# Weight pieces split in thirds between the steps of a forgetting-attention pair

**Trace summary.** How to read it: one execution, slowest core, us unless ns; L and a number is a source line. 1 busy time by engine, 2 the same in 40 slices (tenths; PEclk the granted TensorE clock), 3 DMA queues, 4 the chain that set the end, 5 groups by cost and what they waited for, 6 DMA issues and landing times.

```text
span 1423.7 us, 21486 instructions
## 1 busy us (share of the span) xinstructions
PE 1325.5 (93%) x8862; PEld 1191.2 (84%) x8862; DVE 897.9 (63%) x1293; ACT 681.9 (48%) x971; POOL 149.8 (11%) x234
## 2 busy tenths in 40 slices
PE   5999999999998998999999799799999789899997
PEld 5987899878997886799998677699999666799997
DVE  4456478878557544655544666667767587676665
ACT  4344455535435534544333555544454476444443
POOL 7000030032000000020000221000000060000000
PEclk9999999999999999899999899899999899999999
DMA  8531355513644435365566423256665322266662
GB/s 276 178 119 62 121 178 178 178 60 119 222 159 139 176 119 148 93 203 178 178 183 203 148 73 121 74 151 191 190 193 183 115 90 75 87 183 190 184 189 72
DMA packets 207167, 212.67 MB, mean 149 GB/s; under 512 B 7393, under 2 KB 153779, under 8 KB 207072
## 3 DMA queue, kind: packets, MB, share of 16 engines
q1 hardware_dynamic: 204288, 206.25, 45.6%
q0 software_dynamic: 2480, 4.02, 0.9%
q10 hardware_dynamic: 304, 1.05, 0.2%
HBM read 210.25 MB, written 1.05 MB: 148 GB/s over the span
## 4 chain that ended last, share of the span: by engine, by line
PE 67%; DVE 6%; ACT 4%; issue 1%; POOL 0%; DVEq 0%; ACTq 0%
PE psum_a L459 8%; PE psum_b L459 8%; PE psum_a L461 8%; PE psum_a L460 8%; PE psum_b L461 8%; PE psum_b L460 8%; PE psum_c L459 4%; PE psum_c L460 4%; PE psum_c L461 4%; PE psum_c L577 2%; DVE w_lo L449 1%; PE psum_c L2221 1%; ACT w_hi L439 1%; PE psum_c L2191 1%; ACT mla_prob L2869 1%
## 5 line engine op out<-in xcount | busy, mean ns | idle before, releaser
L449 DVE TENSOR_TENSOR w_lo<-raw,w_hi 128x2048 fp32r<-128x2048 f32 (+4 forms) x228 | 438.1, 1957 | 77.2 <-ACT w_hi L439 76.3
L439 ACT ACTIVATE w_hi<-raw 128x2048 fp32r<-128x2048 f32 (+4 forms) x233 | 372.4, 1633 | 28.4 <-PE psum_b L461 13.8
L459 PE MATMUL psum_a<-x_hi,w_hi 128*128 128x256 f32 x752 | 215.2, 286 | 4.7 <-DVE w_lo L449 4.7
L459 PE MATMUL psum_b<-x_hi,w_hi 128*128 128x256 f32 x752 | 214.8, 286 | 0.8 <-issue 0.8
L460 PE MATMUL psum_a<-x_lo,w_hi 128*128 128x256 f32 x752 | 214.0, 285 | 0.0
L461 PE MATMUL psum_a<-x_hi,w_lo 128*128 128x256 f32 x752 | 213.9, 284 | 0.0
L461 PE MATMUL psum_b<-x_hi,w_lo 128*128 128x256 f32 x752 | 213.8, 284 | 0.0
L460 PE MATMUL psum_b<-x_lo,w_hi 128*128 128x256 f32 x752 | 213.7, 284 | 0.0
L459 PEld LDWEIGHTS psum_a<-x_hi,w_hi 128*128 128x128 f32 x752 | 145.9, 194 | 6.3 <-DVE w_lo L449 5.1
L459 PEld LDWEIGHTS psum_b<-x_hi,w_hi 128*128 128x128 f32 x752 | 145.6, 194 | 2.3 <-issue 0.9
L460 PEld LDWEIGHTS psum_a<-x_lo,w_hi 128*128 128x128 f32 x752 | 145.8, 194 | 1.4
(11 more groups left out here) (488 smaller groups left out, 2497.3 us busy)
## 6 DMA issues: line engine op xcount, KB each, us to landing
raw<-in_ffn_w_up_dram SPq DMA_DIRECT2D x88, 512.0 KB, 5.1
raw<-in_w_in_dram SPq DMA_DIRECT2D x40, 1024.0 KB, 5.7
raw<-in_w_gu_dram SPq DMA_DIRECT2D x44, 512.0 KB, 5.2
raw<-in_ffn_w_down_dram SPq DMA_DIRECT2D x44, 512.0 KB, 3.7
raw<-in_w_down_dram SPq DMA_DIRECT2D x22, 512.0 KB, 5.8
raw<-in_w_br_ssm_dram SPq DMA_DIRECT2D x8, 1024.0 KB, 5.1
raw<-in_w_xkv_dram SPq DMA_DIRECT2D x8, 1024.0 KB, 5.9
raw<-in_w_out_dram SPq DMA_DIRECT2D x8, 1024.0 KB, 5.1
```

Of the source, the lines that this page charges most:

```text
L439: act.activation(k.w_hi[:, s, 0:size], k.raw[:, s, 0:size], ACT.Copy).then_inc(*k.rounded.at(*key))
L449: dve.tensor_tensor(k.w_lo[:, s, 0:size], k.raw[:, s, 0:size], k.w_hi[:, s, 0:size].bitcast(F32), ALU.subtract).then_inc(*k.split.at(*key))
L459: pe.matmul(out_ap, l[0], r[0], start=start, stop=False, skip_group_check=True)
```

**Old kernel.**

| what | value |
|---|---|
| median of 3 runs | 1429.99 us (1428.25 to 1430.64) |
| the profiled execution, its own time | 1425.4 us |
| its span in the profile | 1423.7 us |
| TensorE matmul busy | 1325.5 us (93%) |
| VectorE busy | 897.9 us (63%) |
| ScalarE busy | 681.9 us (48%) |
| chain that ended last, by engine | PE 67%, DVE 6%, ACT 4% |
| VectorE's splits (L449) | 228, 438.1 us |
| DMA, mean | 149 GB/s |

**Task.**

```python
def fox_mixer(p, b_f, q_gain, k_gain):
    q, k, v, f = jnp.split(p, [MIX_WIDTH, 2 * MIX_WIDTH, 3 * MIX_WIDTH], axis=-1)
    q = rmsnorm(to_heads(q, N_MIX_HEADS), q_gain) * HEAD_DIM ** -0.5
    k = rmsnorm(to_heads(k, N_MIX_HEADS), k_gain)
    log_f = jax.nn.log_sigmoid(f.astype(jnp.float32) + b_f.astype(jnp.float32))
    cum = lax.cumsum(log_f, axis=1).transpose(0, 2, 1)
    return from_heads(causal_block_attention(q, k, to_heads(v, N_MIX_HEADS), cum))
...
        logits = jnp.einsum('bhqd,bhkd->bhqk', qc, k).astype(jnp.float32)
        if log_decay is not None:
            logits = logits + args[2][..., None] - log_decay[:, :, None, :]
...
        p = jax.nn.softmax(logits, axis=-1).astype(v.dtype)
        return jnp.einsum('bhqk,bhkd->bhqd', p, v)
...
        x = x + jnp.concatenate([o_mix, o_mem], axis=-1) @ w_out[i]
```

**Patch.** In `dve_fox` the second of pair 2's two pieces, and the pieces of pairs 3, 4, 5 and 7, are no longer split by one instruction each but by three, each on a third of the columns, placed at different steps of the pair. The first third waits for the rounded piece, the last one signals that the piece is split. In pair 3 the copy of the rows of `fu2` also moves behind the copies of the probabilities and keys. The helper `dve_split_third` stood further down in the file and moves up.

```diff
--- before.py
+++ after.py
@@ -449,6 +449,20 @@
         dve.tensor_tensor(k.w_lo[:, s, 0:size], k.raw[:, s, 0:size], k.w_hi[:, s, 0:size].bitcast(F32),
                           ALU.subtract).then_inc(*k.split.at(*key))
     k.dve_split_at += n
+
+
+def dve_split_third(k, j):
+
+    dve, s = k.nc.vector, k.dve_split_at % SLOTS
+    key, parts = k.pieces[k.dve_split_at]
+    n = parts[0][1] * parts[0][2]
+    at = slice(n * j // 3, n * (j + 1) // 3)
+    if j == 0:
+        dve.wait_ge(*k.rounded.by(*key))
+    t = dve.tensor_tensor(k.w_lo[:, s, at], k.raw[:, s, at], k.w_hi[:, s, at].bitcast(F32), ALU.subtract)
+    if j == 2:
+        t.then_inc(*k.split.at(*key))
+        k.dve_split_at += 1
 
 
 
@@ -2439,30 +2453,39 @@
     dve_fox_peaks(k, 2)
     dve_fox_normalize(k, 2)
     dve_fox_sums(k, "fu1")
-    dve_split(k, 2)
+    dve_split(k, 1)
     dve_fox_turn_prob(k, 2)
     dve_fox_turn(k, 3)
+    dve_split_third(k, 0)
     dve_fox_out(k, 2)
+    dve_split_third(k, 1)
+    dve_split_third(k, 2)
     dve_fox_peaks(k, 3)
     dve_fox_normalize(k, 3)
-    dve_split(k, 1)
-    dve_fox_rows(k, "fu2")
+    dve_split_third(k, 0)
+    dve_split_third(k, 1)
     dve_fox_turn_prob(k, 3)
     dve_fox_turn(k, 4)
+    dve_fox_rows(k, "fu2")
     dve_fox_out(k, 3)
+    dve_split_third(k, 2)
     dve_fox_peaks(k, 4)
     dve_fox_normalize(k, 4)
     dve_fox_sums(k, "fu2")
-    dve_split(k, 1)
+    dve_split_third(k, 0)
     dve_fox_turn_prob(k, 4)
     dve_fox_turn(k, 5)
+    dve_split_third(k, 1)
+    dve_split_third(k, 2)
     dve_fox_values(k, "fv0", k.fv, 512)
     dve_fox_out(k, 4)
     dve_fox_peaks(k, 5)
     dve_fox_normalize(k, 5)
-    dve_split(k, 1)
+    dve_split_third(k, 0)
     dve_fox_turn_prob(k, 5)
     dve_fox_turn(k, 6)
+    dve_split_third(k, 1)
+    dve_split_third(k, 2)
     dve_fox_out(k, 5)
     dve_fox_peaks(k, 6)
     dve_fox_normalize(k, 6)
```

More of the change, by code:

```diff
@@ L2483, in pool_fox @@
         pool_fox_rows(k, unit)
[L2490 to L2501, removed]
 def lat_squares(k, m, at, n):
```

**Predicted.** The prediction took TensorE to set the pace, almost never idle between 830 and 905 us. Its terms, -1.68 - 0.28 - 0.05 + 0.15 = -1.9 us, gave 1428.1 us, between 1426.4 and 1430.0.

**After the run.** Change in run time: -0.28%.

| | before | changed |
|---|---|---|
| median of 9 runs each | 1428.91 us (1426.37 to 1430.69) | 1425.55 us (1421.77 to 1426.67) |
| ratio | 1 | 0.9972, 95% interval 0.9961 to 0.9983 |
| the profiled execution, its own time | 1425.4 us | 1426.67 us |
| its span | 1423.7 us | 1425.3 us |
| its mean granted TensorE clock | 0.974 | 0.970 |

The kernel is faster by 3.4 us by the medians, by 4.0 us (2.4 to 5.6) by the ratio. The forecast was 1428.1 us, between 1426.4 and 1430.0: the direction was right, the size too small by half. The two profiled executions stand the other way round, 1425.4 us before and 1426.67 us after.

The account below looks back on a forecast made before the run.

Parts of the forecast that it names:

- The wait of 1.68 us in pair 2 goes whole: Pair 2, TensorE's products with the values: with one piece ahead of VectorE's probability copy, all 1.68 us of waiting disappear.
- The 0.28 us of pair 5 go, 0.05 us of pair 7: TensorE's wait before the value products: 0.28 us saved in pair 5, at most 0.05 us in pair 7.
- Two thirds ahead of the copy of the values in pair 4 cost up to 0.15 us: Pair 4, VectorE: two thirds, about 1.55 us, delay the value copy to near 876.5 us; TensorE loses up to 0.15 us.
- In pair 2 the last two thirds delay the peaks by about 1 us, against 1.3 us of slack: Pair 2, VectorE: peaks come about 1 us later, within some 1.3 us of slack before the next transposes.
- The last third of pair 7 fits into VectorE's wait for ScalarE: Pair 7: the third fits VectorE's 1.38 us wait for ScalarE's rounding of the next piece; later additions don't move.
- Sum of the layer, -1.9 us: Pairs 2, 5, 7 and 4 together: -1.68 - 0.28 - 0.05 + 0.15 = -1.9 us.
- The strongest way to the other side: Thirds in pairs 3 and 4 delay each next product about 1.5 us beyond slack, ending at 1431 us; no separate chance.
- Carried to the end, since the stretch behind is bound by TensorE: Behind the layer: the whole -1.9 us lasts to the kernel's end, giving 1428.1 us, 0.13% less.

**Why the prediction was wrong in size.**

The main cause of the measured gain is TensorE's clock behind the layer, not the waits inside it. The change takes 0.8 us of waits out of the forgetting layer; what follows comes earlier, and the granted clock then no longer halves behind the short waits in the next layer and at the end. Shown by this: in a usual run of before (mean granted clock 0.969) the granted clock averages 0.83 from 1175 to 1185 us and 0.77 from 1220 to 1235 us, in the changed kernel 1.00 and 0.89, and 3.7 of the 4.5 us between two such traces open there and at the end of the kernel. Delaying the changed kernel's later part by 1.00 us of unread matmuls brought those stretches back and cost 4.1 us (1429.6 us); delaying the later part of the kernel before by the same matmuls took the stretches away and gained 3.5 us (1425.1 us). So the size of the gain, and in part its direction, is luck of placement: with those matmuls in both kernels the changed one is 4.5 us slower.

Point by point:

- **The wait of 1.68 us in pair 2 goes whole.** Right: the product that waited starts 1.76 us earlier against what stands ahead of it. Pair 2 alone, with the other pairs as before, took 1425.2 us, as much off as the whole change.
- **The 0.28 us of pair 5 go, 0.05 us of pair 7.** Right: 0.42 us together.
- **Two thirds ahead of the copy of the values in pair 4 cost up to 0.15 us.** Wrong by a factor of nine: 1.37 us. The two thirds were taken at about 1.55 us from about 874.25 us. They took 2.49 us beside GpSimd's scaling of the rows, and two thirds without it take 1.65 us. They also began 0.43 us later than reckoned: the copy of the keys ahead of them first waits for ScalarE's copy of the queries (0.39 us in the row). With pair 4 alone put back to the whole split the kernel took 1421.3 us, 4.1 us less than the change; 1.31 us of that is this wait, the rest opens behind the layer in the traces, 0.9 us near 921 us and 1.5 us near 1110 us, again at half-clock stretches.
- **In pair 2 the last two thirds delay the peaks by about 1 us, against 1.3 us of slack.** Right, but close: the peaks start 3.64 us behind the products and not 2.36 us, so 1.28 us later, and TensorE has no wait between pair 2's products and pair 4's.
- **The last third of pair 7 fits into VectorE's wait for ScalarE.** Right: the wait shrank from 1.38 to 0.60 us.
- **Sum of the layer, -1.9 us.** It was -0.8 us, and the difference is the term of pair 4 (1.37 us of loss and not 0.15).
- **The strongest way to the other side** (thirds ahead of the peaks of pair 3 and of the values of pair 4 eat the gain) happened in part: in pair 4, and not in pair 3, where the peaks' delay stayed hidden behind TensorE's tiles.
- **"Carried to the end, since the stretch behind is bound by TensorE."** This is the step that failed most. TensorE sets the pace there, but at a clock that depends on where its waits fall. By the medians 3.4 us were gained; the layer gave 0.8 us of them, so about 2.6 us came behind it, where the prediction had nothing. In 60 runs of before whose clock is known, 50 have 0.966 to 0.970 and take 1427.8 us or more, and 10 have 0.973 or 0.974 and take 1423.5 to 1426.2 us. The trace that the prediction read belongs to the ten: its own time of 1425.4 us lay 2.9 us under the fastest of the three timed runs known then. From that trace the half-clock stretches near 1179, 1227 and 1418 us could not be seen, and so not what their loss would bring. The hint was in the table: an execution that far below its kernel's times isn't the run that is timed.

Why the wait in pair 4 grew can be read with the Trainium skill: the page "SBUF — State Buffer", section "Who interferes with whom", says that a VectorE instruction with two SBUF inputs contends with a GpSimd instruction that reads SBUF, and that the order of issue decides which of the two blocks. The traces agree: both sides stretched, the two thirds from 1.65 to 2.49 us and GpSimd's two instructions from 2.05 us (pair 4 in the first trace of before) to 3.34 us. In pair 2 of the kernel before, where a whole split was under way when GpSimd began, GpSimd took 3.51 us and the two splits 4.49 us, no more than twice 2.29 us. Three thirds in place of one whole split in pair 2 took 4.12 instead of 2.43 us for the same reason, as it seems; no run took GpSimd's work away to prove it.

What stays open is why the same program, with the same waits, has the low clock in five of six runs and not in the sixth. The page "TensorE: Matmul & The Clock Gate", section "What's actually happening", says that the monitor behind the clock runs free and isn't reset when a kernel starts. No run here shows what happens at a kernel's start. What the traces show is that what the clock does behind the waits near 1176 us goes by where they lie against its own earlier half-clock stretch. Counted from the begin of that stretch, near 1117 us in most traces, the matmuls behind the wait start 58.84 to 58.91 us later in the three traces that have half clock right behind, and 58.23 to 58.64 us later in the seven that have none; in the two traces of before it is 58.84 and 58.36 us. A few tenths of a microsecond decide, and no run here controls them.

**What to carry to other kernels.**

Before reading a difference of a fraction of a per cent off two traces, hold each trace's own time and mean granted clock against the timed runs of its kernel; a trace that lies outside them shows another run than the one that is timed. Where TensorE waits again and again for one to five microseconds, a change of one microsecond far upstream can move the time by about four either way. To see how much of a difference is placement, run the change and its baseline also with a microsecond of unread matmuls ahead of those waits: here the change was 3.4 us faster without them and 4.5 us slower with them, so neither number is its worth. And take the duration of a split from a place where GpSimd does the same beside it (two thirds took 1.65 us alone and 2.49 us beside it), and put small pieces behind the last copy that TensorE waits for, not ahead of it.

**What the runs showed of the hardware.**

- A half-clock stretch can follow short waits: 0.95, 0.44 and 0.18 us, all between 1175 and 1179 us, ahead of one in the usual run of before, and 2.04 us ahead of one near 1418 us. Whether one follows the first three turned on 0.2 us: they had one at 58.84 us or more behind the begin of the last half-clock stretch, and none at 58.64 us or less.
- A wait of 1.67 or 1.68 us that stood alone in pair 2 had none behind it in the two traces of before; one of 3.50 us did.
- More matmuls made a kernel faster: seven of them, 1.00 us, took 3.5 us off the kernel before.
- A third of a piece takes 0.86 us alone and 1.64 us beside GpSimd; the whole piece takes 2.29 us.
